# Recurrent norm ahead of the sparse attention's sum, and splits through six slots from the fourth output unit

### Which function is being tuned?

```python
h = rms_norm(x, g_mix)
proj = h @ w_in
y_a = gated_deltanet(...)              # o = rms_norm(o, g_out) * silu(z) at its end: the "recurrent output"
y_b = indexed_sparse_attention(...)    # softmax over the chosen keys, divided by its sum
x = x + concat(y_a, y_b) @ w_out       # 8 units "wo", 128 rows of w_out each
h = rms_norm(x, g_xattn)
x = x + cross_attention(h, mem)        # 4 units "xq", the attention, 4 units "xo"
h = rms_norm(x, g_ffn)
x = x + (silu(gate) * up) @ w_down     # 44 units "gu" and 22 units "dn"
```

### Which lines change?

The recurrent norm is put ahead of the sparse attention's sum in the plan, its transposes ahead of the residual's matmuls, and both low halves of YT stand together. The split slots turn through six from the fourth output unit (three from the ninth before were the same slots). A split can stand as two steps, the high part (ScalarE) in one place and the low part (VectorE) in another. The norm's reciprocal and the second part of VectorE's cross-attention become steps of their own.

```diff
-N_XQ = N_WO + 8
 def ws_slot(n):
-    if n < N_XQ:
+    if n < N_WO:
         return n % RING
-    j = (n - N_XQ + RING) % WS_C
-    return j if j >= RING else (j + N_XQ) % RING
+    j = (n - N_WO) % WS_C
+    return j if j >= RING else (j + N_WO) % RING
...
+    def highs(count):
+        nonlocal next_split
+        for n in range(next_split, next_split + count):
+            assert WS_BEFORE[n] in used
+            plan.append(("split_hi", n))
+        next_split += count
+
+    def lows(count):
+        nonlocal next_low
+        for n in range(next_low, next_low + count):
+            plan.append(("split_lo", n))
+        next_low += count
...
+    add("dsa_rec")
+    add("gdn_norm")
     add("dsa_sum")
     add("values", SH // 2 - 1, 0)
     add("values", SH // 2 - 1, 1)
     add("dsa_out")
-    add("gdn_norm")
+    add("gdn_out")
     add("residual", 0, 0)
     add("residual", 0, 1)
-    for k in WO_ORDER[:2]:
-        use("wo", k)
-    add("gdn_out")
+    add("y_low")
     new_slots = True
-    for i, k in enumerate(WO_ORDER[2:]):
+    splits(3)
+    for i, k in enumerate(WO_ORDER):
         use("wo", k, hold=True)
-        splits((1, 1, 3, 0, 0, 0)[i])
+        if i < 5:
+            splits(1)
+    highs(3)
 
     add("add", 0)
     add("norm", 0)
     add("residual", 1, 0)
-    splits()
+    lows(3)
     for i in range(4):
-        use("xq", i, hold=i >= 2)
+        use("xq", i, hold=True)
+    highs(3)
+    lows(1)
     add("residual", 1, 1)
     add("xattn")
-    splits()
+    lows(1)
+    add("xattn_end")
+    lows(1)
+    splits(1)
     for k in range(4):
-        use("xo", k, hold=k >= 2)
+        use("xo", k, hold=True)
+        if k == 0:
+            splits(1)
+    highs(2)
     add("add", 1)
     add("norm", 1)
+    lows(2)
+    add("norm_rs")
     splits()
...
# VectorE
-            def dsa_sum():
+            def dsa_rec():
                 dve.wait_ge(ex, SH)
                 dve.reciprocal(lrec[:, :], lsum[:, :]).then_inc(yb, 1)
...
+            def y_low():
                 dve.wait_ge(y_hi, 1)
                 dve.wait_ge(yb, 2)
                 low(YT[:, 1, 4:8, :], v4(yB[:, :]), YT[:, 0, 4:8, :]).then_inc(y_lo, 1)
+                dve.wait_ge(yg_, 1)
+                dve.wait_ge(y_hi, 2)
+                low(YT[:, 1, 0:4, :], yg[:, :, :], YT[:, 0, 0:4, :]).then_inc(y_lo, 1)
...
             def gdn_out():
...
-                dve.wait_ge(yg_, 1)
-                dve.wait_ge(y_hi, 2)
-                low(YT[:, 1, 0:4, :], yg[:, :, :], YT[:, 0, 0:4, :]).then_inc(y_lo, 1)
...
+            def norm_rs():
+                dve.wait_ge(r_act, 4)
+                dve.reciprocal(rs[:, 11:12], sd[:, 11:12]).then_inc(r_dve, 1)
...
+            def xattn_end():
                 dve.wait_ge(xa_pe, 5)
                 dve.tensor_copy(PTx[:, 1, :], ps[:, 7, :]).then_inc(xa_dve, 1)
```

More of the change, by code:

```diff
@@ L127, in make_plan @@
     used = set()
-    next_split = 0
+    next_split = next_low = 0
     new_slots = False
     def splits(most=NU):
-        nonlocal next_split
+        nonlocal next_split, next_low
         while next_split < NU and most:
@@ L137, in splits @@
                 break
+            assert next_low == n
             plan.append(("split", n))
             most -= 1
-            next_split += 1
+            next_split = next_low = n + 1
+    def highs(count):
[9 more added lines that the diff above has]
+        next_low += count
+        assert next_low <= next_split
     def use(*unit, hold=False):
@@ L1797, in ff_tr @@
                 copy(AT_[:, j % 2, 0, :, :], v4(ps[:, 4 + j % 2, 0:256])).then_inc(f_hi, 1)
-            run({"split": split, "norm_x": norm_x, "norm_h": norm_h, "iq_out": iq_out, "k_sq": k_sq, "k_norm": k_norm, "k_tr": k_tr, "small_out": small_out,
+            run({"split": split, "split_hi": split, "norm_x": norm_x, "norm_h": norm_h, "iq_out": iq_out, "k_sq": k_sq, "k_norm": k_norm, "k_tr": k_tr, "small_out": small_out,
                  "iq_tr": iq_tr, "small_tr": small_tr, "unit_dk": unit_dk, "v_out": v_out, "round": round_, "gates": gates, "gate_sums": gate_sums,
@@ L2173, in norm @@
                     low(h[:, 1], v4(ps[:, 4 + j, :]), h[:, 0]).then_inc(r_lo, 1)
[L2174 to L2177, removed]
+                if i == 0:
                     dve.wait_ge(r_act, 1)
                     dve.tensor_scalar(own_eps[:, 0:1], ss[:, 10:11], EPS / D, EPS * EPS, ALU.mult, ALU.add).then_inc(r_dve, 1)
+            def norm_rs():
+                dve.wait_ge(r_act, 4)
+                dve.reciprocal(rs[:, 11:12], sd[:, 11:12]).then_inc(r_dve, 1)
             def xattn():
@@ L2217, in ff_tr @@
                 low(AT_[:, j % 2, 1, :, :], v4(ps[:, 4 + j % 2, 0:256]), AT_[:, j % 2, 0, :, :]).then_inc(f_lo, 1)
-            run({"split": split, "norm_x": norm_x, "norm_h": norm_h, "k_sq": k_sq, "k_norm": k_norm, "small_out": small_out, "iq_tr": iq_tr, "unit_dk": unit_dk,
+            run({"split": split, "split_lo": split, "norm_x": norm_x, "norm_h": norm_h, "k_sq": k_sq, "k_norm": k_norm, "small_out": small_out, "iq_tr": iq_tr, "unit_dk": unit_dk,
                  "score_end": score_end, "round": round_, "mask": mask, "gates": gates, "tap": conv, "k_gram": k_gram, "k_scales": k_scales,
                  "q_ones": q_ones, "dq_out": dq_out, "dq_norm": dq_norm, "prep": prep, "ks": from_keys, "s": s_step, "out": chunk_out, "lmax": logits,
-                 "probs": probs, "dsa_sum": dsa_sum, "dsa_out": dsa_out, "mem_norm": mem_norm, "mem_tr": mem_tr, "mem_k_sq": mem_k_sq, "mem_k": mem_k, "gdn_norm": gdn_norm, "gdn_out": gdn_out, "add": add,
-                 "norm": norm, "xattn": xattn, "ff_act": ff_act, "ff_tr": ff_tr})
+                 "probs": probs, "dsa_rec": dsa_rec, "dsa_out": dsa_out, "y_low": y_low, "mem_norm": mem_norm, "mem_tr": mem_tr, "mem_k_sq": mem_k_sq, "mem_k": mem_k, "gdn_norm": gdn_norm, "gdn_out": gdn_out, "add": add,
+                 "norm": norm, "norm_rs": norm_rs, "xattn": xattn, "xattn_end": xattn_end, "ff_act": ff_act, "ff_tr": ff_tr})
 def stream_of(w_in, w_out, w_xq, w_xkv, w_xo, w_gu, w_down):
```

### Where does the old version spend its time?

The page is one execution under the profiler, slowest core; times in us unless marked ns, Lnnn a source line. Parts: engine busy times, 40 slices in busy tenths (PEclk is TensorE's granted clock), DMA queues, the critical chain, the costliest instruction groups (busy, mean ns, idle before and its releaser), DMA issues.

```text
span 586.1 us, 13456 instructions; the slowest of 8 cores (579.9 to 586.1 us)
## 1 busy us (share of the span) xinstructions
PE 553.7 (94%) x5742; PEld 454.8 (78%) x5742; DVE 388.7 (66%) x617; ACT 345.7 (59%) x543; POOL 57.9 (10%) x118
## 2 busy tenths in 40 slices
PE   7999999999999999999888979989988989999997
PEld 5998797789998888777788757756666778888885
DVE  4972727793235666977778534665546857999994
ACT  6852656567987887333664222244335768988782
POOL 3077000000002000710000001012200000000000
PEclk9899989999999999999989989999999999999999
DMA  7952311018337112221530912120160998999990
GB/s 227 312 147 68 137 37 37 0 37 260 136 102 258 36 37 73 73 74 39 161 131 2 300 63 75 31 116 2 39 251 2 294 335 312 297 347 336 313 348 36
DMA packets 22971, 86.19 MB, mean 147 GB/s; under 512 B 2764, under 2 KB 3839, under 8 KB 22272
## 3 DMA queue, kind: packets, MB, share of 16 engines
q1 hardware_dynamic: 22912, 85.34, 44.4%
HBM read 79.56 MB, written 5.77 MB: 146 GB/s over the span
## 4 chain that ended last, share of the span: by engine, by line
PE 75%; DVE 11%; ACT 6%; issue 5%; DMA 1%; SPq 0%; ACTq 0%; DVEq 0%
PE ps L894 19%; PE ps L896 18%; PE ps L895 18%; DVE WS L1818 4%; PE ps L1139 3%; PE ps L1277 2%; ACT WS L1489 2%; PE ps L1036 2%; PE ps L1242 2%; DMA WR<-weights 1%; PE ps L1302 1%; PE ps L1078 1%; PE ps L1219 1%; PE ps L1233 1%; DVE xn L1841 1%
## 5 line engine op out<-in xcount | busy, mean ns | idle before, releaser
L1818 DVE TENSOR_TENSOR WS<-WR,WS 128x1024 fp32r<-128x1024 f32 (+1 forms) x127 | 152.2, 1226 | 74.1 <-ACT WS L1489 70.3
L1489 ACT ACTIVATE WS<-WR 128x1024 fp32r<-128x1024 f32 (+1 forms) x127 | 131.5, 1053 | 58.0 <-PE ps L896 54.0
L894 PE MATMUL ps<-WS,HS 128*128 128x256 f32 (+1 forms) x288 | 87.6, 304 | 1.2 <-ACT relu L1588 0.7
L895 PE MATMUL ps<-WS,HS 128*128 128x256 f32 (+1 forms) x288 | 85.8, 298 | 0.0
L896 PE MATMUL ps<-WS,HS 128*128 128x256 f32 (+1 forms) x288 | 85.8, 298 | 0.0
L894 PE MATMUL ps<-HS,WS 128*128 128x512 f32 (+2 forms) x176 | 68.6, 390 | 0.6 <-issue 0.6
L895 PE MATMUL ps<-HS,WS 128*128 128x512 f32 (+2 forms) x176 | 66.1, 376 | 0.0
L896 PE MATMUL ps<-HS,WS 128*128 128x512 f32 (+2 forms) x176 | 66.1, 376 | 0.0
L894 PEld LDWEIGHTS ps<-WS,HS 128*128 128x128 f32 x288 | 56.0, 195 | 4.0 <-DVE WS L1818 1.2
L896 PEld LDWEIGHTS ps<-WS,HS 128*128 128x128 f32 x288 | 56.0, 194 | 1.4
L895 PEld LDWEIGHTS ps<-WS,HS 128*128 128x128 f32 x288 | 56.0, 195 | 1.2
(11 more groups left out here) (352 smaller groups left out, 1030.0 us busy)
## 6 DMA issues: line engine op xcount, KB each, us to landing
WR<-weights SPq DMA_DIRECT2D x126, 512.0 KB, 10.2
X<-xw SPq DMA_DIRECT2D x8, 512.0 KB, 11.2
kd_spill<-kD SPq DMA_DIRECT2D x1, 2048.0 KB, 10.5
vd_spill<-vD SPq DMA_DIRECT2D x1, 2048.0 KB, 10.8
kD<-kd_spill SPq DMA_DIRECT2D x1, 2048.0 KB, 14.8
vD<-vd_spill SPq DMA_DIRECT2D x1, 2048.0 KB, 7.7
M_in<-mem SPq DMA_DIRECT2D x2, 512.0 KB, 6.0
mem_spill<-M_in SPq DMA_DIRECT2D x1, 1024.0 KB, 8.4
```

What stands on the lines that cost most here:

```text
L894: pe.matmul(acc, lhs[1], rhs[0], start=start, stop=False, skip_group_check=True)
L895: pe.matmul(acc, lhs[0], rhs[1], start=False, stop=False, skip_group_check=True)
L1489: return act.activation(dst, src, ACT.Copy, **kw)
L1818: dve.tensor_tensor(s[:, 1, 0:cols], WR[raw_slot(n)][:, 0:cols], s[:, 0, 0:cols].bitcast(F32), ALU.subtract).then_inc(lo_made, 1)
```

### What were the times without the change?

| | before |
|---|---|
| median of 3 runs | 589.41 us (588.28 to 599.0) |
| profiled execution, its own time | 587.81 us |
| its span, slowest of 8 cores | 586.1 us |
| TensorE matmul busy | 553.7 us (94%) |
| VectorE busy | 388.7 us (66%) |
| ScalarE busy | 345.7 us (59%) |
| VectorE, low halves of splits, x127 | 152.2 us, 1226 ns each |
| ScalarE, high halves of splits and other copies of that form, x127 | 131.5 us, 1053 ns each |
| loads of weights, x126 | 512 KB each, 10.2 us to landing |

### What happened to the run time?

New time over old: 0.9874, so faster.

| | before | after |
|---|---|---|
| median | 589.01 us (588.28 to 599.0, 4 runs) | 581.56 us (579.32 to 583.05, 4 runs) |
| ratio after/before | | 0.9874, 95% interval 0.9826 to 0.9923 |
| profiled execution, its own time | 587.81 us | 582.77 us |
| its span, slowest core | 586.1 us (core 0) | 581.1 us (core 1) |

The kernel is faster, by 4.5 to 10.3 us at the ends of the interval, and by less than 2%. A repeat beside new runs of before (last experiment) gave 0.9941 (0.9914 to 0.9968). The two intervals overlap only between 4.5 and 5.1 us.

What follows compares the result with a forecast made beforehand. Bound by short chains over three engines with weight units between, from last recurrent chunk to first SwiGLU unit. Gains 2.1 + 0.7 + 2.5 + 0.4 = 5.7 us, less 0.4 us, gave 584.1 us, range 581.5 to 588.0.

Steps and rivals of the forecast that it cites:

- Output units: Waits for the recurrent half of YT and for splits with three slots nearly all go; gain 2.1 us.
- The 0.1 us put down for the transposes moved ahead: Cost of about 0.1 us for transposes moved ahead of the first output unit.
- The gap in the query units: One gap of 0.7 us closes, as the query units' splits are made during the output units.
- The copy of the queries (xqn): Cross-attention's opening copy waits behind six VectorE splits; at most four stay, the queue is about empty; gain 2.5 us.
- The norms: At the last norm VectorE is free for the first half; gain 0.4 us.
- Late loads: 0.4 us taken off for a late load or ScalarE's splits standing before the residual copies.
- the loads' lead is kept: Weights' loads are released by the same event as the new slots, some 6.8 us earlier, so they keep their lead.
- the win survives as an earlier start of SwiGLU: Behind the change TensorE is full, so whatever is won must survive as that stage's earlier start.
- The feared way to the other side: SwiGLU does not follow the earlier start, gives the gain back, adds waits: about 590 us; no chance of its own.

Runs made afterwards that it cites:

- last experiment: The changed kernel, unaltered, run once more at an undisturbed clock beside new runs of the kernel before; ratio 0.9941 (0.9914 to 0.9968).

### Why the prediction held, and which term of it missed

**The outcome and its cause.** The kernel took 581.56 us against 589.01 us, ratio 0.9874 (0.9826 to 0.9923); a repeat gave 0.9941 (0.9914 to 0.9968). There are two causes, read from TensorE's marks. The first is that TensorE, in the output units, no longer waits for the recurrent half of their input (1.42 us ahead of the fifth unit) nor stops for its transposes (0.48 us ahead of the third): 13.04 us became 10.80 us on the median core. The second is that VectorE's queue of splits, between the output units and SwiGLU, is out of the way of cross-attention, the query units and the norms (another 2.6 us). Together they are 4.8 us of the 141.8 us from the first output matmul to the end, on every core without a late load. With the earlier norm alone that stretch was 139.7 us, so 2.1 us are its own; the work moved ahead of the first output matmul cost nothing there, 6.76 us in both kernels.

**Output units: 2.1 us was predicted, 2.24 us came.** Right in mechanism and size. The prediction gave part of it to fresh split slots. The kernel with the earlier norm and the old three slots has 10.98 us there, so slots and places of the splits together are worth 0.2 us of it. The 0.1 us put down for the transposes moved ahead did not come.

**The gap in the query units, closed by splits made ahead of it: 0.7 us was predicted, 0.67 us came.** Right.

**The copy of the queries (xqn) that opens cross-attention and stood behind VectorE's six splits: 2.5 us was predicted, 1.17 us came. This is the step that missed.** The copy itself moved as predicted: it began 2.85 us behind the start of the last query matmul and now 0.43 us, 2.4 us less. But the gain was read at the copy, and the chain goes on through the transposes of the queries on TensorE. These start 1.30 us after the copy has ended, because six filler matmuls, which compute nothing that is used, stand ahead of them on TensorE. Before, the fillers ran in the shadow of VectorE's queue; now they end last. Without them the transposes follow 1.17 us behind the last query matmul instead of 2.42, and the stretch is 135.8 us: 1.25 us was theirs. With two more low parts ahead of the copy, 1.9 us of queue cost only 0.63 us, again 1.26 us hidden. The Trainium skill, PSUM — Partial Sum Buffer, section Engine vs sequencer instructions, says that a weight load may overlap matmuls in flight, while matmuls start and complete in program order. The trace agrees: the transposes stand behind the fillers and start at 466.43 us, though their input was ready at 465.13 us.

**The norms: 0.4 us was predicted for the last and nothing for the first; 0.45 us and 0.24 us came.** The last norm gained because VectorE was free for the first half of the add, as said. The first had a wait of the same kind, which the prediction did not price: VectorE was still at three low parts when the output units ended, and began the first residual add 0.84 us behind the last output matmul's start, where it now begins at 0.17 us. Only 0.24 us of that was won, as a high part (ScalarE's half of a split) stands ahead of the residual's copies. With that part moved behind the norm, the first norm takes 3.3 us instead of 3.78 us.

**Late loads: 0.4 us was taken off, and this is about what they cost.** On cores where the fourth load behind the release (the event that lets the weights' loads go on) came late, ScalarE held the residual's copies: 0.6 us on one core of the profiled execution, and 0.6 to 1.4 us on three of eight in the repeat. Moving that high part behind the norm took this wait away: the first norm was 3.31 to 3.34 us on seven cores, and 3.54 us on the eighth, where the third load now came late by 0.2 us to ScalarE ahead of the copies. The prediction's word that the loads' lead is kept was right for SwiGLU and too easy for the first loads.

**That the win survives as an earlier start of SwiGLU.** Right: the stage from its first matmul to the end took 96.52 us before and 96.56 us after, and TensorE was busy in all 10 us of the window from 510 to 520 us. The feared way to the other side, a SwiGLU stage that gives the gain back, did not come.

**Where 584.1 us and 581.56 us differ.** The prediction's terms came to 5.7 us, less 0.4 us for late loads: 5.3 us off the 589.41 us known then for the kernel before, or 4.9 us off the 589.01 us with its fourth run. The stages show 4.8 us on a core without a late load: 1.3 us are missing at the copy, and 0.5 us more than predicted came elsewhere. That the predicted 5.3 us lie so near those 4.8 us is in part luck: the 0.4 us taken off and the 0.5 us from elsewhere make up for most of the miss at the copy. The measured 7.4 us is 2.6 us above the stages. No stage has them, and the repeat shows 3.5 us; the median over the cores' spans is 4.6 to 4.9 us under that of before in both sets of runs. In the first four executions the slowest core was 2.2 us above that median, against 4.1 us before and 4.8 us in the repeat. So 1.9 us of the 2.6 us are the spread of the slowest core, small in those four by what looks like chance; why it was small there is not shown, and 0.7 us have no account.

**What was not seen at all: the parts need each other.** With the splits in their new places but the norm where it was, the kernel was slower, 1.0069 (1.0039 to 1.01): the first norm took 6.3 to 9.9 us, because ScalarE waited for loads that start 6.9 us later. The prediction summed the parts; the sum holds only for the whole, since the norm also releases the loads.

### What carries over to other kernels?

Size a shortened wait at the next instruction of the engine that carries the chain on, not at the one that was waiting: what ran in the shadow of the wait (here 1.25 us of fillers) becomes the new end. A piece of work that waits for a load, put ahead of a chain's copies on an in-order engine, ties the chain to that load; with loads 7 us later it cost 2.3 to 5.9 us here, and before such work is moved forward, what releases its load has to move too. On eight cores read the stages on every core: the slowest core was 2.2 to 4.8 us above the median core, while stages repeated within 0.1 us wherever no load was late and the clock was undisturbed.

### What did the runs show of the hardware?

Loads of one kernel land unevenly over the cores. In the kernel without the fillers the loads of 512 KB start 0.7 us behind the first output matmul on every core, and the fourth lands between 8.2 us and 13.7 us behind it. In the four profiled executions at an undisturbed clock that had its split ahead of the residual's copies, one to three of eight cores were late by it, by 0.5 to 2.4 us in the first norm. The DMA engines' share was 0.93 to 1.04 on all eight cores meanwhile (446 to 455 us, the kernel without fillers), on late cores and others.

In one pair of runs the granted clock fell to 0.81 on most cores, for more than 100 us. The rows are from core 3 of the changed kernel, run again (us, busy of PE, PEld, DVE, ACT, POOL, clock, DMA share, GB/s):

```profile
400.00:440.00 40.00, 38.26 (x386) 28.15 (x383) 22.84 (x45) 18.44 (x34) 4.17 (x4) 1.00 0.35 111
440.00:500.00 60.00, 59.11 (x274) 49.75 (x273) 44.60 (x55) 44.40 (x63) 0.00 (x0) 0.83 0.85 284
500.00:590.00 90.00, 89.04 (x350) 73.43 (x348) 69.46 (x72) 58.96 (x69) 0.00 (x0) 0.81 0.70 230
```

The SwiGLU stage took 110.4 us there against 96.5 us on cores at 1.00. That is 14% longer, where the clock alone (1/0.81) would make it 23%; the matmuls start 0.263 us apart against 0.227 us, 16%. So the stage follows TensorE's clock only in part. The Trainium skill, TensorE: Matmul & The Clock Gate, section Seeing it yourself, describes a current limiter that takes a whole die, four cores, to 13/16 of the clock, 0.81. The 0.81 of these rows agrees with that figure. The reach does not: in the same execution cores 2 and 3 of the first die were at 0.81 from 500 to 570 us, and cores 0 and 1 of that die at 1.00. No run here shows what set it off; in undisturbed executions all eight cores did the same work at a mean clock of 0.97 to 1.00.
